# Attention maxima: one reduction over a head's first two score banks, and another bank order on odd heads

## The chip, the cores and the metric

The kernel runs on one core of a Trainium2 chip. The metric is device time in microseconds (us) of one execution, lower is better. Times of repeated runs are given by their median.

## The reference

One layer of a backbone for 256 context tokens and 1024 latent tokens, width 1024, in float32. Only its attention matters here. There are 8 query heads of width 128 and 2 key/value heads, so 4 query heads share one key/value head. Latent queries see the 512 cached context keys and the 1024 latent keys in one softmax:

```python
def one_block(qi):
    s = jnp.einsum('bqkgd,bskd->bkgqs', qi, k).astype(jnp.float32) * scale
    p = jax.nn.softmax(s, axis=-1).astype(v.dtype)
    return jnp.einsum('bkgqs,bskd->bqkgd', p, v)
```

`qi` is a block of 128 queries. The softmax needs the maximum over the 1536 scores of each query and head. The rest of the layer (modulation, projections, a pooling branch, merge, a mixture of experts, the final norm) is untouched by the change.

## The kernel before

The latent attention is split into 16 units, one for each of 8 blocks of 128 queries times 2 key/value heads (`units`, `over_units`). Units 1 to 6 and 9 to 14 run in hardware loops of two units each; units 0, 7, 8 and 15 are written out. The engines run their own in-order programs and meet through semaphores.

Scores. A head g (0 to 3) of a unit has 1536 scores per query: three banks of PSUM of 512 columns. TensorE's `head` (L1447 to L1469) computes bank b = 0, 1, 2 in this order, each with three matmuls (high and low parts of keys and queries, L1467 to L1469); the third raises `a_scored` by one. An even head lies in PSUM banks 0 to 2, an odd head in banks 1 to 3 (`scores_at`; in unit 0 the odd heads lie in banks 4 to 6). `keys_at(g, b)` says in which bank of the head's three the key block b goes: even heads 0, 1, 2, odd heads 2, 0, 1. Ahead of block b = 1, TensorE waits until ScalarE's exp of the head before is done, since the banks overlap. The text calls the three banks of a head the first, second and third in the order in which TensorE fills them.

Maxima. VectorE's `head` (L1991 to L2002) reduces each bank as soon as it is complete: a maximum of the first (L1995), of the second (L1997), the larger of the two (L1998), a maximum of the third (L2000), and nmax (L2001), the larger one times the negative scale. `own.step` makes VectorE wait for the instruction's own completion before the next one. ScalarE's exp (L1769) waits for nmax and turns the 1536 scores into `prob`, in the order in which they lie in PSUM.

Probabilities times values, for the unit before (w, while x is scored). TensorE's `block_` (L1488 to L1501) handles 12 chunks of 128 keys, three for each g: four transposes per chunk (L1498) into one of three PSUM buffers (chunk c uses buffer c % 3), after the buffer was released by VectorE's `pT_lo` of chunk c - 3 (`a_t_lo`), and then the values of chunk c - 3 (L1481, L1482, L1484; L1484 needs pT_lo of its chunk). ScalarE copies each transposed chunk (L1775, pT_hi), VectorE takes the remainder (L2007, pT_lo). `k = keys_at(h, c // 4) + c % 4 * P` finds a chunk in `prob`.

Order of work. TensorE: `block_(w, g)`, then `head(x, g + 1)`, for g = 0 to 3; after g = 3 comes head 0 of the next unit and `tail(w)` (four transposes for the row of 1/sum, L1512, and the values of chunks 9 to 11). VectorE, for each g: `low(w, 3g + 1)`, `head(x, g + 1)`, `low(w, 3g + 2)`, `low(w, 3g + 3)`; head 0 of the next unit takes the place of head 4. In unit 7 `v_low` follows for the second key/value head, and behind unit 8 the weights of the merge are split. GpSimd prepares q_hi and q_lo of the next unit.

Of the kernel before, what the change touches and what calls it, by code (L numbers as in the profile page):

```python
# [8 lines left out]
ALU = mybir.AluOpType  # L9
ACT = mybir.ActivationFunctionType  # L10
AX = mybir.AxisListType
# [42 lines left out]
class Tally:  # L54
# [5 lines left out]
    def step(self, ins):  # L60

        ins.then_inc(self.sem, 1)
        self.n += 1
        self.eng.wait_ge(self.sem, self.extra + self.n)
# [9 lines left out]
def build(nc, io, last_block=99):  # L74
    with ExitStack() as ctx:
# [14 lines left out]
        psum = ctx.enter_context(nc.psum_tensor("psum", [P, 4096], F32))  # L90
# [4 lines left out]
        def small(name, shape):  # L95
            n = 4 * int(np.prod(shape[1:]))
            small_at[0] += (n + 31) // 32 * 32
            return at(name, shape, F32, small_at[0] - (n + 31) // 32 * 32)
# [11 lines left out]
        q_row = [small(f"q_row{j}", [P, 2, GRP]) for j in range(2)]  # L110
# [5 lines left out]
        rmax = small("rmax", [P, 4])  # L116
        nmax = small("nmax", [P, 2, GRP])
# [53 lines left out]
        s = {}  # L171
# [845 lines left out]
        def latent(u, kv):  # L1017

            qt = u - 8 * kv
            return Unit(u, kv, (qt + CTX_TILES) * P, None, LAT_KEYS, CTX)  # L1020
# [11 lines left out]
        def banks_scored(x, g):  # L1032
            return 12 * x.u + 3 * g
# [4 lines left out]
        def over_units(eng, prologue, step, epilogue, own=None, per=0, merge_weights=lambda: None):  # L1038

            prologue()  # L1040
            for kv in range(KV):
                with eng.Fori(0, 3) as i:
                    if own:
                        own.enter(i, per)
                    for r in (1, 2):
                        w, x, n = (latent(2 * i + 8 * kv + r + d, kv)._replace(par=(r + d) % 2) for d in (-1, 0, 1))
                        step(w, x, n)
                    if own:
                        own.leave(3)
                for u in ((7, 8) if kv == 0 else (15,)):  # L1050
                    step(units[u - 1], units[u], units[u + 1] if u < 15 else None, second=(u == 7))
                if kv == 0:
                    merge_weights()
            epilogue(units[15])

        def first_unit(x):
            return isinstance(x.u, int) and x.u == 0

        def scores_at(x, g):

            return g % 2 * (2048 if first_unit(x) else 512)

        def keys_at(g, b):

            return 512 * ((b + 2) % 3 if g % 2 else b)

        def split_rows(kv, g):

# [48 lines left out]
        o = 0  # L1117
# [92 lines left out]
        with nc.Block() as block:  # L1210
# [235 lines left out]
            def _(pe):  # L1446
                def head(x, g):  # L1447

                    if g == 0:
                        pe.wait_ge(s["a_q_lo_r"], x.u + 1)  # L1450
                        if not first_unit(x):
                            pe.wait_ge(s["a_q_row"], x.u)
                    if not first_unit(x):
                        if g == 1:
                            pe.wait_ge(s["a_row"], x.u)
                        pe.wait_ge(s["a_exped"], 4 * x.u + g - 1)
                    elif g == 1:
                        pe.wait_ge(s["c_gate1"], 1)
                    elif g:
                        pe.wait_ge(s["a_exped"], g - 1)  # L1460
                    for b in range(3):
                        if b == 1 and not first_unit(x):
                            pe.wait_ge(s["a_exped"], 4 * x.u + g)
                        o = scores_at(x, g) + keys_at(g, b)
                        o = psum[:, o:o + 512]
                        k = slice(x.key0 + 512 * b, x.key0 + 512 * (b + 1))
                        pe.matmul(o, q_hi[x.par][:, g, :], kT_hi[:, x.kv, k], start=True, stop=False)  # L1467
                        pe.matmul(o, q_hi[x.par][:, g, :], kT_lo[:, x.kv, k], start=False, stop=False)  # L1468
                        pe.matmul(o, q_lo[x.par][:, g, :], kT_hi[:, x.kv, k], start=False, stop=True).then_inc(s["a_scored"], 1)  # L1469
# [18 lines left out]
                def block_(x, g):  # L1488

                    if g == 0:  # L1490
                        pe.wait_ge(s["a_exped"], 4 * x.u + 4)
                    for c in chunks(x, g):
                        b = c % 3
                        pe.wait_ge(s[f"a_t_lo{b}"], uses(x, g))
                        for h in range(GRP):
                            o = TP + 512 * b + h * P
                            k = keys_at(h, c // 4) + c % 4 * P
                            mm = pe.transpose(psum[:, o:o + P], prob[x.par][:, h, k:k + P], ident[:])  # L1498
                        mm.then_inc(s[f"a_turned{b}"], 1)
                        if c >= 3:  # L1500
                            values(x, c - 3)  # L1501
# [486 lines left out]
            def _(dve):  # L1988
                own = Tally(dve, s["a_dve_c"])

                def head(x, g):  # L1991

                    at_ = lambda b: psum[:, scores_at(x, g) + keys_at(g, b):scores_at(x, g) + keys_at(g, b) + 512]
                    dve.wait_ge(s["a_scored"], banks_scored(x, g) + 1)
                    nc.vector.reduce_max(rmax[:, 0:1], at_(0), AX.X)  # L1995
                    dve.wait_ge(s["a_scored"], banks_scored(x, g) + 2)
                    own.step(nc.vector.reduce_max(rmax[:, 1:2], at_(1), AX.X))  # L1997
                    own.step(nc.vector.tensor_tensor(rmax[:, 3:4], rmax[:, 0:1], rmax[:, 1:2], ALU.max))  # L1998
                    dve.wait_ge(s["a_scored"], banks_scored(x, g) + 3)
                    own.step(nc.vector.reduce_max(rmax[:, 2:3], at_(2), AX.X))  # L2000
                    nc.vector.scalar_tensor_tensor(nmax[:, x.par, g:g + 1], rmax[:, 2:3], rmax[:, 3:4], q_row[x.par][:, 1, g:g + 1],  # L2001
                                                   ALU.max, ALU.mult).then_inc(s["a_neg_max"], 1)  # L2002

                def low(x, c):
# [22 lines left out]
                def step(w, x, n, second=False):  # L2027
                    for g in range(GRP):
                        low(w, 3 * g + 1)
                        if g < GRP - 1:  # L2030
                            head(x, g + 1)
                        elif n is not None:
                            head(n, 0)
                        low(w, 3 * g + 2)
                        if g < GRP - 1:
                            low(w, 3 * g + 3)
                        if second:
                            v_low(1, g)
                    inverse_sums(x)
                    out(w)  # L2040
                    low(x, 0)

                def prologue():
                    head(units[0], 0)
                    for g in range(GRP):
                        if g < GRP - 1:
                            head(units[0], g + 1)
                        v_low(0, g)
                    inverse_sums(units[0])
                    head(units[1], 0)  # L2050
                    low(units[0], 0)
# [19 lines left out]
                dve.wait_ge(s["a_q_hi_r"], 1)  # L2071
                nc.vector.tensor_tensor(q_lo[0][:], qT[:, 0:GRP, CTX:CTX + P], q_hi[0][:], ALU.subtract).then_inc(s["a_q_lo_r"], 1)  # L2072
                own.step(nc.vector.tensor_copy(q_row[0][:], q_tab[:, CTX_TILES, 0, :, :]))
                over_units(dve, prologue, step, epilogue, own, 24, merge_weights=merge_weights)
                own = Tally(dve, s["r_dve_c"])
                tt, ts = nc.vector.tensor_tensor, nc.vector.tensor_scalar
                dve.wait_ge(s["a_pv_out"], 17)
# [165 lines left out]
                for c in range(2):  # L2243
                    x = by_expert[:].rearrange("p t g e -> p t (g e)")
# [103 lines left out]
                own = Tally(dve, s["f_dve_c"])  # L2348
# [134 lines left out]
```

## Time and profile before

| | |
|---|---|
| three timed runs | 1657.57, 1659.3, 1660.28 us (median 1659.3) |
| profiled execution | 1655.22 us, its span 1653.4 us |
| granted TensorE clock, mean | 0.966 |
| TensorE matmul busy | 1542.7 us (93%) |
| VectorE busy | 981.2 us (59%) |
| ScalarE busy | 645.2 us (39%) |
| GpSimd busy | 293.2 us (18%) |

Names in the profile: PE is TensorE (PEld its weight loads), DVE is VectorE, ACT is ScalarE, POOL is GpSimd. A row of the timeline gives start, duration, engine, line, operation and tiles; an idle time ahead of it and what ended it stand in brackets. The end of a matmul is its start plus its duration, and is modelled. The latent attention runs from 575.6 to about 950 us.

### The profile page before, as it was taken

The numbers are of one execution on the slowest core, as the hardware profiler recorded it, in microseconds if no ns is written. First come the engines' busy times: TensorE is split into PE (matmuls) and PEld (weight loads), VectorE is DVE, ScalarE is ACT, GpSimd is POOL, SyncE is SP. The second block draws the span as 40 slices with busy tenths as digits, with TensorE's granted clock in tenths as the row PEclk, the third lists the DMA queues.
The fourth block names the chain that finished last, engine by engine and source line by source line (L and its number), as shares of the span: only waits on it lengthen the run. The fifth ranks groups of instructions, "written<-read, shape, count | busy, mean of one in ns | idle before, by whom it ended". The sixth has DMA issues, their size and how long they took to land.

```text
span 1653.4 us, 22244 instructions
## 1 busy us (share of the span) xinstructions
PE 1542.7 (93%) x8277; PEld 1284.7 (78%) x8277; DVE 981.2 (59%) x1457; ACT 645.2 (39%) x874; POOL 293.2 (18%) x229
## 2 busy tenths in 40 slices
PE   4899999999998889999999999999997599999975
PEld 3688888788887668887888887887886488888852
DVE  6488533045544377778777754334455677677727
ACT  6122121221113465666556621112222166766723
POOL 1021111123224100001000000000000134555420
PEclk9899999999999999999999999999998599999997
DMA  9135344220001010003000034326003369999965
GB/s 381 72 129 209 141 171 152 115 83 25 25 29 61 14 61 1 0 0 140 30 0 0 33 131 170 112 74 226 39 39 140 116 203 281 270 268 274 239 150 221
DMA packets 52731, 199.44 MB, mean 121 GB/s; under 512 B 8506, under 2 KB 17578, under 8 KB 41280
## 3 DMA queue, kind: packets, MB, share of 16 engines
q1 hardware_dynamic: 42432, 173.36, 28.9%
q0 software_dynamic: 10240, 25.28, 7.6%
q8 instruction: 39, 0.64, 0.2%
q14 instruction: 20, 0.16, 0.0%
HBM read 157.03 MB, written 44.63 MB: 122 GB/s over the span
## 4 chain that ended last, share of the span: by engine, by line
PE 42%; DVE 8%; DMA 6%; ACT 4%; issue 3%; POOL 1%; SPq 1%; DVEq 0%; POOLq 0%; ACTq 0%
PE psum L1542 8%; PE psum L1672 4%; PE psum L1498 4%; PE psum L1612 4%; PE psum L1693 3%; DMA xg<-h2d,x_row 3%; PE psum L1676 2%; PE psum L1621 2%; PE psum L1484 2%; PE psum L1481 2%; PE psum L1482 2%; PE psum L1467 2%; PE psum L1469 2%; PE psum L1468 2%; ACT prob L1769 2%
## 5 line engine op out<-in xcount | busy, mean ns | idle before, releaser
L351 PE MATMUL psum<-h_hi,w_hi 128*128 128x512 f32 (+1 forms) x768 | 198.3, 367 | 9.1 <-DVE h_lo L772 5.5
L351 PE MATMUL psum<-h_lo,w_hi 128*128 128x512 f32 (+1 forms) x768 | 193.9, 361 | 0.0
L351 PE MATMUL psum<-h_hi,w_lo 128*128 128x512 f32 (+1 forms) x768 | 192.9, 360 | 0.0
L2007 DVE TENSOR_TENSOR pT_lo<-psum,pT_hi 128x512 fp32r<-128x512 f32 x192 | 126.3, 686 | 55.2 <-ACT pT_hi L1775 55.0
L351 PEld LDWEIGHTS psum<-h_hi,w_hi 128*128 128x128 f32 x768 | 129.7, 191 | 33.3 <-issue 10.6
L351 PEld LDWEIGHTS psum<-h_lo,w_hi 128*128 128x128 f32 x768 | 129.3, 190 | 23.1
L351 PEld LDWEIGHTS psum<-h_hi,w_lo 128*128 128x128 f32 x768 | 128.8, 190 | 23.1
L669 POOL TENSOR_TENSOR w_lo<-w_raw,w_hi 128x1024 fp32r<-128x1024 f32 x32 | 79.7, 2493 | 358.6 <-ACT w_hi L525 358.6
L1775 ACT CAST pT_hi<-psum 128x512 fp32r<-128x512 f32 x192 | 104.5, 588 | 84.2 <-PE psum L1498 84.0
L810 DVE SCALAR_TENSOR_TENSOR ada_junk<-adaT,cs_rows 128x1024 f32<-128x1024 f32 x64 | 84.6, 1322 | 66.5 <-DMA adaT<-in_w_adaT 63.3
L1769 ACT ACTIVATE prob<-psum,nmax,q_row 128x1536 f32<-128x1536 f32 x64 | 104.6, 1634 | 32.5 <-DVE nmax L2001 32.5
L1498 PEld LDWEIGHTS psum<-ident,prob 128*128 128x128 f32 x768 | 91.0, 141 | 31.5 <-DVE pT_lo L2007 15.5
L1498 PE MATMUL psum<-ident,prob 128*128 128x128 f32 x768 | 112.0, 275 | 3.2 <-DVE pT_lo L2007 2.8
L1672 PE MATMUL psum<-xT,gu_hi 128*128 128x432 f32 x512 | 111.4, 371 | 2.2 <-DVE xT L2286 2.2
L1672 PEld LDWEIGHTS psum<-xT,gu_hi 128*128 128x128 f32 x512 | 97.0, 194 | 6.7 <-issue 2.5
L1481 PE MATMUL psum<-pT_hi,v_hi 128*128 128x512 f32 x192 | 88.7, 462 | 0.0
L1467 PE MATMUL psum<-kT_hi,q_hi 128*128 128x512 f32 x192 | 78.4, 408 | 6.9 <-DVE q_lo L2072 3.5
L2290 DVE TENSOR_TENSOR gu_lo<-gu_raw,gu_hi 128x2048 fp32r<-128x2048 f32 x32 | 73.3, 2294 | 19.3 <-ACT gu_hi L1902 19.1
L1469 PE MATMUL psum<-kT_hi,q_lo 128*128 128x512 f32 x192 | 76.6, 399 | 0.0
L1484 PE MATMUL psum<-pT_lo,v_hi 128*128 128x512 f32 x192 | 76.0, 396 | 0.1
L1468 PE MATMUL psum<-kT_lo,q_hi 128*128 128x512 f32 x192 | 75.8, 395 | 0.0
L1482 PE MATMUL psum<-pT_hi,v_lo 128*128 128x512 f32 x192 | 75.3, 392 | 0.0
(359 smaller groups left out, 2896.6 us busy)
## 6 DMA issues: line engine op xcount, KB each, us to landing
gu_raw<-in_w_gu SPq DMA_DIRECT2D x32, 1024.0 KB, 5.8
w_raw<-in_w_in SPq DMA_DIRECT2D x16, 1024.0 KB, 4.8
adaT<-in_w_adaT SPq DMA_DIRECT2D x16, 1024.0 KB, 6.1
dn_raw<-in_w_dn SPq DMA_DIRECT2D x16, 1024.0 KB
gates<-gst SPq DMA_DIRECT2D x14, 640.0 KB, 3.1
y_sum<-stage SPq DMA_DIRECT2D x12, 512.0 KB, 5.0
xt<-in_x SPq DMA_DIRECT2D x10, 512.0 KB, 6.9
merged<-gates SPq DMA_DIRECT2D x8, 640.0 KB, 3.9
```

The source lines that it names most:

```text
L351: mm = pe.matmul(psum[:, par_sets[j] + g:par_sets[j] + g + w], a[j][:, k, :], b[:, k, g:g + w], start=(k == 0 and a is w_hi and b is h_hi) ...
L1467: pe.matmul(o, q_hi[x.par][:, g, :], kT_hi[:, x.kv, k], start=True, stop=False)
L1468: pe.matmul(o, q_hi[x.par][:, g, :], kT_lo[:, x.kv, k], start=False, stop=False)
L1469: pe.matmul(o, q_lo[x.par][:, g, :], kT_hi[:, x.kv, k], start=False, stop=True).then_inc(s["a_scored"], 1)
L1481: pe.matmul(o, v_hi[v], pT_hi[b][g % 2][:], start=(c == 0), stop=False)
L1482: pe.matmul(o, v_lo[v], pT_hi[b][g % 2][:], start=False, stop=False)
L1484: mm = pe.matmul(o, v_hi[v], pT_lo[b][g % 2][:], start=False, stop=last)
L1498: mm = pe.transpose(psum[:, o:o + P], prob[x.par][:, h, k:k + P], ident[:])
L1542: mm = pe.matmul(psum[:, o + g:o + g + w], a[:, k, :], b[:, k, g:g + w], start=(k == 0 and a is w_h and b is a_hi), stop=(k == depth - 1 a ...
L1672: pe.matmul(psum[:, GU_PS[c][h]:GU_PS[c][h] + 4 * T], gu_hi[q][:, c, k, h * P:(h + 1) * P], xT[q][:, k, :], start=(k == 0), stop=False)
L1769: nc.scalar.activation(prob[x.par][:, g, 0:x.keys], psum[:, scores_at(x, g):scores_at(x, g) + x.keys], ACT.Exp, bias=nmax[:, x.par, g:g + ...
L2007: nc.vector.tensor_tensor(pT_lo[b][g % 2][:], psum[:, TP + 512 * b:TP + 512 * b + 512], pT_hi[b][g % 2][:], ALU.subtract).then_inc(s[f"a_t ...
```

## The change

`keys_at` swaps two banks of odd heads: key blocks 0, 1, 2 now go to banks 2, 1, 0 of the head's three. So the first two blocks that TensorE completes lie next to each other in PSUM on every head (banks 0 and 1 of an even head, 2 and 1 of an odd one). VectorE's `head` then waits once for both, takes their maximum with one reduction over 1024 columns, waits for the third and reduces it as before. The small maximum of two columns is gone. The results alternate between two pairs of columns of `rmax`, by the head's parity. The count of VectorE's own waits per two units falls from 24 to 16.

```diff
--- before.py
+++ after.py
@@ -1062,7 +1062,7 @@
 
         def keys_at(g, b):
 
-            return 512 * ((b + 2) % 3 if g % 2 else b)
+            return 512 * (2 - b if g % 2 else b)
 
         def split_rows(kv, g):
 
@@ -1991,14 +1991,13 @@
                 def head(x, g):
 
                     at_ = lambda b: psum[:, scores_at(x, g) + keys_at(g, b):scores_at(x, g) + keys_at(g, b) + 512]
-                    dve.wait_ge(s["a_scored"], banks_scored(x, g) + 1)
-                    nc.vector.reduce_max(rmax[:, 0:1], at_(0), AX.X)
+                    o = scores_at(x, g) + 512 * (g % 2)
+                    both = psum[:, o:o + 1024]
                     dve.wait_ge(s["a_scored"], banks_scored(x, g) + 2)
-                    own.step(nc.vector.reduce_max(rmax[:, 1:2], at_(1), AX.X))
-                    own.step(nc.vector.tensor_tensor(rmax[:, 3:4], rmax[:, 0:1], rmax[:, 1:2], ALU.max))
+                    own.step(nc.vector.reduce_max(rmax[:, 2 * (g % 2) + 1:2 * (g % 2) + 2], both, AX.X))
                     dve.wait_ge(s["a_scored"], banks_scored(x, g) + 3)
-                    own.step(nc.vector.reduce_max(rmax[:, 2:3], at_(2), AX.X))
-                    nc.vector.scalar_tensor_tensor(nmax[:, x.par, g:g + 1], rmax[:, 2:3], rmax[:, 3:4], q_row[x.par][:, 1, g:g + 1],
+                    own.step(nc.vector.reduce_max(rmax[:, 2 * (g % 2):2 * (g % 2) + 1], at_(2), AX.X))
+                    nc.vector.scalar_tensor_tensor(nmax[:, x.par, g:g + 1], rmax[:, 2 * (g % 2):2 * (g % 2) + 1], rmax[:, 2 * (g % 2) + 1:2 * (g % 2) + 2], q_row[x.par][:, 1, g:g + 1],
                                                    ALU.max, ALU.mult).then_inc(s["a_neg_max"], 1)
 
                 def low(x, c):
@@ -2071,7 +2070,7 @@
                 dve.wait_ge(s["a_q_hi_r"], 1)
                 nc.vector.tensor_tensor(q_lo[0][:], qT[:, 0:GRP, CTX:CTX + P], q_hi[0][:], ALU.subtract).then_inc(s["a_q_lo_r"], 1)
                 own.step(nc.vector.tensor_copy(q_row[0][:], q_tab[:, CTX_TILES, 0, :, :]))
-                over_units(dve, prologue, step, epilogue, own, 24, merge_weights=merge_weights)
+                over_units(dve, prologue, step, epilogue, own, 16, merge_weights=merge_weights)
                 own = Tally(dve, s["r_dve_c"])
                 tt, ts = nc.vector.tensor_tensor, nc.vector.tensor_scalar
                 dve.wait_ge(s["a_pv_out"], 17)
```

## Rows read from the trace of the kernel before

**Rows 1.** The page: its first line

```profile
span 1653.4 us, 22244 instructions
```

**Rows 2.** Busy times by stretch, with granted clock (after POOL), DMA share and GB/s

```profile
601.00:950.00 349.00, 346.66 (x1910) 283.59 (x1910) 271.87 (x517) 213.92 (x332) 29.52 (x43) 1.00 0.06 24
```

**Rows 3.** Chain of waits, unit at 800 us: start us, us, what

```profile
804.00 0.23 PE psum L1469
804.23 0.44 PE psum L1498 x4
...
806.50 0.50 PE psum L1498 x4
```

**Rows 4.** Timeline, VectorE and ScalarE, head 1 of that unit: start us, us, engine, line

```profile
803.14 0.68 DVE L1995 TENSOR_REDUCE rmax<-psum 128x1 f32<-128x512 f32 x1
803.74 0.68 DVE L1997 TENSOR_REDUCE rmax<-psum 128x1 f32<-128x512 f32 x1
804.46 0.16 DVE L1998 TENSOR_TENSOR rmax<-rmax 128x1 f32<-128x1 f32 x1
804.74 0.69 DVE L2000 TENSOR_REDUCE rmax<-psum 128x1 f32<-128x512 f32 x1
805.47 0.22 DVE L2001 SCALAR_TENSOR_TENSOR nmax<-rmax,q_row 128x1 f32<-128x1 f32 x1
805.60 1.28 DVE L2007 TENSOR_TENSOR pT_lo<-psum,pT_hi 128x512 fp32r<-128x512 f32 x2
805.72 1.63 ACT L1769 ACTIVATE prob<-psum,nmax,q_row 128x1536 f32<-128x1536 f32 x1 [0.43 <-DVE nmax L2001]
```

**Rows 5.** Timeline, TensorE, the same head: bank 2's last matmul, a load that waits

```profile
803.15 0.39 PE L1469 MATMUL psum<-kT_hi,q_lo 128*128 128x512 f32 x1
...
806.34 0.42 PEld L1498 LDWEIGHTS psum<-ident,prob 128*128 128x128 f32 x4 [0.28 <-DVE pT_lo L2007]
```

**Rows 6.** Timeline, heads 2, 3 and the next unit's head 0

```profile
808.56 0.68 DVE L1995 TENSOR_REDUCE rmax<-psum 128x1 f32<-128x512 f32 x1
808.68 0.39 PE L1469 MATMUL psum<-kT_hi,q_lo 128*128 128x512 f32 x1
...
813.98 0.68 DVE L1995 TENSOR_REDUCE rmax<-psum 128x1 f32<-128x512 f32 x1
814.15 0.39 PE L1469 MATMUL psum<-kT_hi,q_lo 128*128 128x512 f32 x1
815.30 0.47 DVE L1998 TENSOR_TENSOR rmax<-rmax 128x1 f32<-128x1 f32 x1
...
819.72 0.68 DVE L1995 TENSOR_REDUCE rmax<-psum 128x1 f32<-128x512 f32 x1
819.84 0.39 PE L1469 MATMUL psum<-kT_hi,q_lo 128*128 128x512 f32 x1
```

**Rows 7.** Timeline, TensorE, the tail of that unit

```profile
822.92 0.19 PEld L1484 LDWEIGHTS psum<-pT_lo,v_hi 128*128 128x128 f32 x1 [0.15 <-DVE pT_lo L2007]
823.02 0.39 PE L1484 MATMUL psum<-pT_lo,v_hi 128*128 128x512 f32 x1
```

**Rows 8.** Groups of VectorE by line and form: busy us, mean ns

```profile
L2148 DVE TENSOR_TENSOR h<-psum,gt_row 128x1024 f32<-128x1024 f32 x10 | 12.3, 1225 | 55.2 <-PE psum L1621 55.2
L2000 DVE TENSOR_REDUCE rmax<-psum 128x1 f32<-128x512 f32 x64 | 44.3, 692 | 7.3 <-PE psum L1469 0.9
```

**Rows 9.** Timeline of the opening, unit 0: a bank's end and a waiting reduction

```profile
580.56 0.40 PE L1469 MATMUL psum<-kT_hi,q_lo 128*128 128x512 f32 x1
580.99 0.69 DVE L1997 TENSOR_REDUCE rmax<-psum 128x1 f32<-128x512 f32 x1
```

**Rows 10.** Timeline in unit 7, head 3: the second bank and the first reduction

```profile
744.80 0.40 PE L1469 MATMUL psum<-kT_hi,q_lo 128*128 128x512 f32 x1
745.09 0.68 DVE L1995 TENSOR_REDUCE rmax<-psum 128x1 f32<-128x512 f32 x1
```

**Rows 11.** Timeline of TensorE, the longest wait inside unit 1

```profile
600.86 0.66 PE L1498 MATMUL psum<-ident,prob 128*128 128x128 f32 x4 [0.94 <-DVE pT_lo L2007]
```

## The prediction

> **What bounds the kernel now.** I read the table of stretches first. Between 601 and 950 us, where the attention of 15 of the 16 units runs, TensorE is busy for 346.66 of 349.00 us at a granted clock of 1.00, VectorE for 271.87 and ScalarE for 213.92 [rows 2]. So TensorE is the bound of this stage, and a saving on VectorE counts only as far as it shortens a wait of TensorE. Next the chain of waits between 800 and 824 us: it stays on TensorE, but a group of four transposes (L1498) that mostly takes 0.44 us takes 0.50 at 806.50 [rows 3]. The timeline shows why: the group's weight load sat idle for 0.28 us until VectorE had written pT_lo (L2007) [rows 5]. That load waits for `low(w, 3g+2)`, which VectorE issues behind `head(x, g+1)`. The maxima thus sit ahead of something that TensorE already waits for, with almost no slack.
>
> **What is removed and added.** In head 1 of the unit at 803 us VectorE starts the first reduction at 803.14, the second at 803.74, the small maximum at 804.46, the third reduction at 804.74, nmax at 805.47, pT_lo at 805.60; TensorE's load follows at 806.34, which is 0.74 behind pT_lo's start [rows 4, 5]. From first to third reduction: 804.74 - 803.14 = 1.60 us. The change puts one reduction of 128x1024 there. No such reduction is in the trace. Nearest is a tensor_tensor that reads 128x1024 from PSUM, also over two banks, in 1225 ns [rows 8]; it is the lower bound too, as nothing of that size on VectorE is quicker there. The upper bound is two separate reductions, 2 x 0.68 = 1.36 us. Overlapped as they are now, the two take 0.60 + 0.68 = 1.28 [rows 4], and one instruction saves the second's fixed part. I take 1.22. Behind it stays the pause ahead of the third reduction, 804.74 - (804.46 + 0.16) = 0.12 us [rows 4]. New distance: 1.34, so 0.26 us less of VectorE's time per head, 64 x 0.26 = 17 us of busy time in all.
>
> **What the change adds is a later start.** Today the first reduction waits for one bank, the new one for two. TensorE finishes the second bank of head 1 at 803.15 + 0.39 = 803.54, when the first reduction has been running for 0.40 us [rows 4, 5]. In head 2 it is 809.07 against 808.56 (0.51), in head 3 814.54 against 813.98 (0.56), in head 0 of the next unit 820.23 against 819.72 (0.51) [rows 6]. The 0.26 saved is less than the 0.40 to 0.56 lost. From a bank's end to a reduction that waits for it I take 0.04 us: a bank ended at 580.96 and the reduction began at 580.99 [rows 9]. Bounds for it are 0.03 and, for a wait that needs a separate instruction, the 0.12 above.
>
> Queued behind the longer wait on VectorE are the third reduction, nmax, and pT_lo of chunks 3g+2 and 3g+3. ScalarE's exp waits for nmax, TensorE for pT_lo. The other edits have one answer. The swapped order on odd heads only exchanges two banks of equal work; the transposes follow through `keys_at`, and TensorE's wait for the previous exp still stands ahead of bank b = 1. The number of matmuls, transposes and DMAs is the same, and no queue is passed. The small maximum goes (160 ns, and once per unit 0.47 at 815.30, when GpSimd's q_lo runs beside it) [rows 6]; that 0.30 is credited below.
>
> **The sum of one head.** Measured from the end of the second bank (b2), TensorE's load comes at 0.04 (wait) + 1.22 (reduction) + 0.12 (pause) + 0.73 (third reduction to nmax) + 0.13 (nmax to pT_lo) + 0.74 (to the load) = 2.98 us. From the load to the end of its group 0.66 (806.34 to 807.00) [rows 3, 5], then three matmuls of values and the six of the next head's two banks, 9 x 0.23 = 2.06 [rows 3]. The next b2 comes 5.70 us behind this one. This is a closed ring through VectorE and TensorE, so the delay repeats. TensorE alone would need 3 x 0.44 + 18 x 0.23 = 5.44 to 5.46.
>
> The same rule gives the steps of before: the load is 803.14 + 3.20 = 806.34, and the ring 3.20 + 0.66 + 2.06 = 5.92 behind the first reduction, less the 0.40 by which that starts early, is 5.52; measured from 803.54 to 809.07 is 5.53. For head 2 it gives 5.92 - 0.51 = 5.41, so TensorE's own 5.46 should show, measured 5.47; for head 3, with GpSimd's 0.30, 5.92 - 0.56 + 0.30 = 5.66, measured 5.69 [rows 5, 6]. So the three steps take 16.69 now and 3 x 5.70 = 17.10 then: +0.41 us.
>
> The fourth step of a unit passes through the tail. Its last load for pT_lo comes at 822.92, 2.69 behind b2, and the matmul ends at 823.41, just as TensorE's own flow allows [rows 6, 7]. At 2.98 behind b2 it is late by 0.29, and nothing covers it. Per unit +0.41 + 0.29 = +0.70 us.
>
> Ten units run in this pattern (2 to 6 and 10 to 14): +7.0. The rest by the same rule: the opening and unit 1 +0.35; in unit 7 the v_low steps already hold the first reduction until 0.11 ahead of b2 (745.09 against 745.20) [rows 10], and there the shorter reduction gains, -0.2; unit 8 +0.5; unit 9, where the weights for the merge stand ahead, 0; unit 15 +0.75. Sum +8.4 us.
>
> **From the profile to the forecast.** The profiled execution took 1655.2 us, of which 1653.4 are its span [rows 1]; with the change 1663.6. The median of the three timed runs, 1659.3, lies 4.1 above it, so for the median I forecast 1659.3 + 8.4 = 1667.7 us, 0.5% slower. What follows 950 us is released by the end of attention and moves with it.
>
> **A rule weighed.** VectorE is busy for 271.87 of 349.00 us (78%) in this stage, and TensorE waits for it [rows 2, 5]. The Trainium skill (Perfetto Trace Analysis, section Optimizing Scalar/DVE Operations) says two things: grouping into larger operations pays when the engine is saturated; when it isn't, but causes bubbles elsewhere, splitting instructions may finish the work sooner. By the first the change would end as rival (a), by the second as the sum above; the trace, in which the second bank comes 0.40 to 0.56 us after the first reduction starts [rows 4 to 6], agrees with the second.
>
> **The rivals.**
> (a) Faster. The shorter VectorE work acts and the later start doesn't. Place: VectorE's way from exp back to nmax. From exp's start at 805.72 to the next first reduction at 808.56 are 2.84 us and from a first reduction to exp 2.58 (803.14 to 805.72), together 5.42, about as long as TensorE's step [rows 4, 6]; with the change 5.16. If the banks came early enough, the steps would shrink to 5.46, 5.46, 5.46 against 16.69: -0.31 per unit, some -4 to -5 us, 1655. It decides from the point where b2 lies ahead of VectorE's free time. Against it: b2 is later by 0.40 to 0.56 in nearly all heads. Chance 0.09. (The rule of the Trainium skill on grouping, from Perfetto Trace Analysis, section Optimizing Scalar/DVE Operations, would give this outcome.)
> (b) Nothing measurable. The late load costs less than 0.66 to the group's end, because part of it is filled from the queue: at 0.44 the three steps lose 0.66 less than I said, and the change ends between -2 and +3 us: 1657 to 1662.5. For it: the stalled group at 806.50 shows only 0.06 more on the chain. Against: the rule above gives the three measured steps within 0.03. Chance 0.11.
> (c) Slower than the sum. The two-bank reduction takes the upper bound 1.36, or each wait 0.12: +0.08 to +0.22 on every ring, over some 55 rings +4 to +12: 1672 to 1680. Chance 0.12.
> (d) The forecast, +5 to +12 us, 1664 to 1672: 0.68.
> That the change doesn't do what it says is not open: the reduction covers the same 1024 scores. A drop of the granted clock is a small part of (c): a wait of 0.94 us at 600.86 left it at 1.00 afterwards, and the new ones are 0.5 or less [rows 2, 11].
>
> **The numbers.** A change of about 0.2% (3.3 us) is what a measurement can tell from none. Faster by more: 0.09; within: 0.12; slower: 0.79. The range reaches from the inner part of (b) to the middle of (c): 1660.5 to 1676. It leaves out (a), the rest of (b) and the top of (c), together about 0.2.
>
> **What would show it.** Right: L1995, L1997 and L1998 are gone, one reduction of 128x1024 at about 1.22 us; its start follows each bank-2 end by some 0.04 us, with VectorE's idle time put down to L1469; TensorE's loads L1498 and L1484 wait longer for pT_lo; steps from b2 to b2 of 5.70 in heads 1 to 3, a unit of 23.3 to 23.5 us instead of 22.6 to 22.8; the stages before 575 and behind 950 us unchanged in length. Wrong: idle time of TensorE ahead of L1498 that shrinks (then a), steps of 5.46 to 5.55 with late reductions (b), a reduction of 1.3 us or more (c).

## The result, and the profile after

The changed kernel takes 1667.13 us (median of 11 runs, 1662.48 to 1671.94), the kernel before 1659.3 us (11 runs, 1652.73 to 1662.14). The ratio, formed over all runs, is 1.0057 with a 95% interval of 1.0044 to 1.007: slower. The two medians alone would give 1.0047, as the medians differ by 7.8 us. Forecast were 1667.7 us, with a range of 1660.5 to 1676.

The page of the changed kernel, its first two lines and two groups:

```profile
span 1665.8 us, 22020 instructions
PE 1551.7 (93%) x8277; PEld 1285.1 (77%) x8277; DVE 965.1 (58%) x1329; ACT 646.2 (39%) x874; POOL 303.0 (18%) x229
L1997 DVE TENSOR_REDUCE rmax<-psum 128x1 f32<-128x1024 f32 x64 | 78.4, 1224 | 27.8 <-PE psum L1469 27.6
L1498 PEld LDWEIGHTS psum<-ident,prob 128*128 128x128 f32 x768 | 89.6, 140 | 38.0 <-DVE pT_lo L2006 22.5
```

VectorE's busy time fell from 981.2 to 965.1 us, and the new reduction takes 1224 ns. But 27.6 us of idle time now stand ahead of it, ended by the scores (L1469), and the idle time of TensorE's weight loads (L1498) that pT_lo ended is 22.5 us; on the page of before it was 15.5.

Busy times in the same stretch as [rows 2] (PE, PEld, DVE, ACT, POOL, granted clock, DMA share, GB/s):

```profile
601.00:950.00 349.00, 345.75 (x1856) 274.43 (x1855) 253.94 (x393) 206.63 (x322) 29.48 (x43) 1.00 0.06 24
```

The stretch has 1856 matmuls and transposes where it had 1910: TensorE gets through less in the same 349 us, at the same clock. Its busy time hardly shows it (345.75 against 346.66), the count does.

The timeline of head 1 and the start of head 2 in the same unit as [rows 4, 5]:

```profile
806.65 0.40 PE L1469 MATMUL psum<-kT_hi,q_lo 128*128 128x512 f32 x1
807.09 1.23 DVE L1997 TENSOR_REDUCE rmax<-psum 128x1 f32<-128x1024 f32 x1 [0.35 <-PE psum L1469]
808.43 0.69 DVE L1999 TENSOR_REDUCE rmax<-psum 128x1 f32<-128x512 f32 x1
809.16 0.22 DVE L2000 SCALAR_TENSOR_TENSOR nmax<-rmax,q_row 128x1 f32<-128x1 f32 x1
809.29 1.28 DVE L2006 TENSOR_TENSOR pT_lo<-psum,pT_hi 128x512 fp32r<-128x512 f32 x2
...
812.38 0.39 PE L1469 MATMUL psum<-kT_hi,q_lo 128*128 128x512 f32 x1
812.80 1.23 DVE L1997 TENSOR_REDUCE rmax<-psum 128x1 f32<-128x1024 f32 x1 [0.47 <-PE psum L1469]
```

The second bank is complete at 806.65 + 0.40 = 807.05, and the reduction starts at 807.09, 0.04 later. In head 2 it is 812.77 and 812.80. The loads that wait for pT_lo, that of the transposes and, in the next unit's tail, the last one of the values, answer to [rows 5, 7]:

```profile
810.03 0.42 PEld L1498 LDWEIGHTS psum<-ident,prob 128*128 128x128 f32 x4 [0.46 <-DVE pT_lo L2006]
...
827.18 0.19 PEld L1484 LDWEIGHTS psum<-pT_lo,v_hi 128*128 128x128 f32 x1 [0.45 <-DVE pT_lo L2006]
```

The first comes 2.98 us behind its second bank (810.03 - 807.05), and was 2.80 there before (806.34 - 803.54). The second comes at 827.18, 2.98 behind the bank that ends at 824.20. Forecast was 2.98 for both. The table of waits between 601 and 930 us (total us, times, longest) has for the changed kernel

```profile
DVE rmax L1997 <- PE psum L1469: 23.1, 53, 0.5
PEld psum L1498 <- DVE pT_lo L2006: 19.9, 42, 1.3
PEld psum L1484 <- DVE pT_lo L2006: 6.1, 14, 0.5
```

and for the kernel before

```profile
PEld psum L1498 <- DVE pT_lo L2007: 13.4, 41, 1.5
PEld psum L1484 <- DVE pT_lo L2007: 1.6, 8, 0.5
```

**How much of it is the attention.** I measure it from the end of the second bank of unit 0's head 0 to that of unit 15's head 3. The two matmuls that end it are, in the changed kernel and then in the kernel before:

```profile
575.41 0.63 PE L1469 MATMUL psum<-kT_hi,q_lo 128*128 128x512 f32 x1
...
935.20 0.39 PE L1469 MATMUL psum<-kT_hi,q_lo 128*128 128x512 f32 x1
```

```profile
576.94 0.63 PE L1469 MATMUL psum<-kT_hi,q_lo 128*128 128x512 f32 x1
...
927.53 0.40 PE L1469 MATMUL psum<-kT_hi,q_lo 128*128 128x512 f32 x1
```

That is 935.59 - 576.04 = 359.55 us against 927.93 - 577.57 = 350.36: +9.2 us. The profiled executions differ by more, 1667.6 against 1655.2. The other 3.2 us are a sum of both signs: the output projection (L1621) takes 142.3 us against 135.9, +6.4, and what lies ahead of the attention, between the two stages and behind them is 3.2 us shorter. The granted clock in the output projection differed between the two executions (changed kernel, then before, stretches equally far behind the attention within a microsecond):

```profile
1150.00:1165.00 15.00, 12.16 (x49) 11.39 (x50) 8.17 (x17) 5.25 (x9) 0.00 (x0) 0.55 0.44 175
```

```profile
1142.00:1157.00 15.00, 12.22 (x65) 10.49 (x65) 9.82 (x19) 5.61 (x9) 0.00 (x0) 0.78 0.51 201
```

The mean granted clock is 0.55 here and 0.78 there. In a second profile of the changed kernel (experiment 7) the output projection takes 135.6 us with an attention of 359.9, so this part is no effect of the change. That execution took 1661.4 us, +6.2 against before, with +9.5 in the attention and -3.3 outside it. So outside the attention single executions differ by a few us either way, and the effect is best read from the attention alone.

### The profile page after: what moved, and what is told of

The parts are those of the page before. It is cut to its first block, busy times and chain, and to the rows that moved or that the text cites. A ratio compares the mean times of both kernels' runs of the same rounds, so it can differ in the third digit from the quotient of the medians.

```text
span 1665.8 us, 22020 instructions
## 1 busy us (share of the span) xinstructions
PE 1551.7 (93%) x8277; PEld 1285.1 (77%) x8277; DVE 965.1 (58%) x1329; ACT 646.2 (39%) x874; POOL 303.0 (18%) x229
## 4 chain that ended last, share of the span: by engine, by line
PE 48%; DVE 6%; DMA 6%; issue 2%; ACT 2%; POOL 1%; SPq 1%; POOLq 0%; DVEq 0%; ACTq 0%
PE psum L1542 8%; PE psum L1498 5%; PE psum L1672 4%; PE psum L1693 4%; PE psum L1612 4%; DMA xg<-h2d,x_row 3%; PE psum L1484 3%; PE psum L1467 3%; PE psum L1469 2%; PE psum L1676 2%; PE psum L1468 2%; PE psum L1481 2%; PE psum L1482 2%; PE psum L1621 2%; PE psum L1582 1%
## 5 line engine op out<-in xcount | busy, mean ns | idle before, releaser
L1498 PEld LDWEIGHTS psum<-ident,prob 128*128 128x128 f32 x768 | 89.6, 140 | 38.0 <-DVE pT_lo L2006 22.5
L1498 PE MATMUL psum<-ident,prob 128*128 128x128 f32 x768 | 112.7, 276 | 3.6 <-DVE pT_lo L2006 2.0
L1997 DVE TENSOR_REDUCE rmax<-psum 128x1 f32<-128x1024 f32 x64 | 78.4, 1224 | 27.8 <-PE psum L1469 27.6
L1403 POOL DMA_INDIRECT y_sum<-yst,y_row x32 | 74.5, 2329 | 28.3 <-POOL y_row L1401 28.3
L1469 PE MATMUL psum<-kT_hi,q_lo 128*128 128x512 f32 x192 | 76.4, 398 | 0.0
```

## The experiments

All steps are differences between the ends of second banks, of heads 1, 2, 3 of unit 10 and head 0 of unit 11; they are good to 0.01 or 0.02 us. The fourth step (head 0 to head 1) goes through the tail; it is given once inside the hardware loop's body and once where the loop turns, that is, where TensorE goes from the end of the body back to its start. "Attention" is measured as above. Us throughout.

| kernel | 1 to 2 | 2 to 3 | 3 to 0 | 0 to 1 | with a turn | attention |
|---|---|---|---|---|---|---|
| before | 5.53 | 5.47 | 5.69 | 5.89 | 6.18 | 350.36 |
| changed | 5.72 | 5.71 | 5.72 | 6.20 | 6.47 | 359.55 |
| 1 bank order alone | 5.52 | 5.47 | 5.69 | 5.90 | 6.16 | 350.29 |
| 2 late start alone | 5.99 | 5.98 | 5.96 | 6.45 | 6.73 | 374.36 |
| 3 last two merged | 5.58 | 5.58 | 5.58 | 6.06 | 6.36 | 353.70 |
| 4 small maximum behind | 5.49 | 5.44 | 5.46 | 5.89 | 5.89 | 342.67 |
| 5 pT_lo first | 6.21 | 5.75 | 5.77 | 5.90 | 5.89 | 363.89 |
| 6 pT_lo first in the tail | 5.71 | 5.72 | 5.71 | 5.89 | 5.89 | 355.25 |
| 7 changed, again | 5.72 | 5.72 | 5.71 | 6.19 | 6.47 | 359.89 |

### 1. The bank order alone

```diff
-            return 512 * ((b + 2) % 3 if g % 2 else b)
+            return 512 * (2 - b if g % 2 else b)
```

> The kernel before with only the bank order of odd heads changed (key blocks 0, 1, 2 to banks 2, 1, 0); the three reductions and the small maximum stay. My theory (the later start of the reduction is the cause): no change, within 0.2% of before, steps from second bank to second bank in a regular unit 5.5, 5.5, 5.7, 5.9 us as before. Rival (the bank order itself costs, by the exp or the transposes that touch other banks): all or part of the +0.57% appears here, steps up to 5.7.

Measured: ratio 1.0006 (0.999 to 1.0023), every step of the table within 0.02 us of before, attention 350.29 us against 350.36. Timeline of head 2 in unit 10, the first reduction, the second bank, and head 3's second bank:

```profile
812.06 0.68 DVE L1995 TENSOR_REDUCE rmax<-psum 128x1 f32<-128x512 f32 x1
812.18 0.39 PE L1469 MATMUL psum<-kT_hi,q_lo 128*128 128x512 f32 x1
...
817.65 0.39 PE L1469 MATMUL psum<-kT_hi,q_lo 128*128 128x512 f32 x1
```

The reduction starts at 812.06 and the bank ends at 812.57, 0.51 apart as in [rows 6]; the next ends 5.47 later. The order of the banks costs nothing; all of the loss is VectorE's part of the change.

### 2. The late start alone

```diff
-                    dve.wait_ge(s["a_scored"], banks_scored(x, g) + 1)
+                    dve.wait_ge(s["a_scored"], banks_scored(x, g) + 2)
                     nc.vector.reduce_max(rmax[:, 0:1], at_(0), AX.X)
-                    dve.wait_ge(s["a_scored"], banks_scored(x, g) + 2)
```

> The kernel before with one edit: the first reduction waits for the second bank too. Nothing is merged, no work is saved. My theory: the ring from second bank through VectorE to TensorE's transposes closes at 0.04 + 3.20 + 0.66 + 2.06 = 5.96 us in heads 1 to 3 and the tail's load comes 0.55 later than before; +1.76 us for a regular unit, about +24 us in all (ratio 1.0145). Rival (the wait is filled by slack of VectorE, which is idle 22% of the stage, and the changed kernel lost its time elsewhere): 0 to +3 us.

Measured: ratio 1.0166 (1.0138 to 1.0193), attention +24.0 us, unit +1.80 (0.46 + 0.51 + 0.27 + 0.56). VectorE does the same work as before. Its timeline, one head and the next head's first reduction:

```profile
823.26 0.69 DVE L1995 TENSOR_REDUCE rmax<-psum 128x1 f32<-128x512 f32 x1 [0.47 <-PE psum L1469]
824.86 0.69 DVE L1999 TENSOR_REDUCE rmax<-psum 128x1 f32<-128x512 f32 x1
825.59 0.22 DVE L2000 SCALAR_TENSOR_TENSOR nmax<-rmax,q_row 128x1 f32<-128x1 f32 x1
825.72 1.28 DVE L2006 TENSOR_TENSOR pT_lo<-psum,pT_hi 128x512 fp32r<-128x512 f32 x2
...
829.24 0.69 DVE L1995 TENSOR_REDUCE rmax<-psum 128x1 f32<-128x512 f32 x1 [0.47 <-PE psum L1469]
```

From 823.26 to 829.24 are 5.98 us, forecast 5.96. VectorE's idle time elsewhere did not absorb the wait: it now stands idle for 0.47 us ahead of the reduction, and every step grew. In every head of units 2 to 8 and 10 to 15 the first reduction starts 0.04 us behind the second bank. This is the cause of the changed kernel's loss, isolated. The merge (with the bank order, which costs nothing) gives back 374.36 - 359.55 = 14.8 us of it, the 0.26 us by which it shortens each ring.

### 3. The last two banks merged instead

```diff
+                    c = 2 * (g % 2)
+                    o = scores_at(x, g) + 512 * (1 - g % 2)
                     dve.wait_ge(s["a_scored"], banks_scored(x, g) + 1)
-                    nc.vector.reduce_max(rmax[:, 0:1], at_(0), AX.X)
-                    dve.wait_ge(s["a_scored"], banks_scored(x, g) + 2)
-                    own.step(nc.vector.reduce_max(rmax[:, 1:2], at_(1), AX.X))
-                    own.step(nc.vector.tensor_tensor(rmax[:, 3:4], rmax[:, 0:1], rmax[:, 1:2], ALU.max))
+                    nc.vector.reduce_max(rmax[:, c:c + 1], at_(0), AX.X)
                     dve.wait_ge(s["a_scored"], banks_scored(x, g) + 3)
-                    own.step(nc.vector.reduce_max(rmax[:, 2:3], at_(2), AX.X))
+                    own.step(nc.vector.reduce_max(rmax[:, c + 1:c + 2], psum[:, o:o + 1024], AX.X))
...
```

The lines left out give nmax the new columns and set VectorE's own waits per two units from 24 to 8. The bank order is that of before.

> The kernel before with another merge: the first bank is reduced alone as soon as it is there, the second and third (neighbours in PSUM in the old order already) by one reduction of 128x1024 behind the third. My theory: the reduction starts 0.73 us behind the second bank, nmax at 0.73 + 1.22 + 0.04 = 1.99, the load for the transposes at 1.99 + 0.13 + 0.74 = 2.86, ring 2.86 + 0.66 + 2.06 = 5.58; a regular unit +0.07 + 0.17 = +0.24 us, in all +2 to +3 us (ratio 1.001 to 1.002). It removes more VectorE time than the change did. Rival (VectorE's busy time is what counts): 4 us or more faster than before. Rival (a reduction over two banks is what costs): as slow as the changed kernel, +8 to +9 us.

Measured: ratio 1.0025 (1.0008 to 1.0042), attention +3.3 us, three steps of 5.58. Head 2 of unit 10:

```profile
813.19 0.68 DVE L1997 TENSOR_REDUCE rmax<-psum 128x1 f32<-128x512 f32 x1
813.31 0.39 PE L1469 MATMUL psum<-kT_hi,q_lo 128*128 128x512 f32 x1
814.42 1.22 DVE L1999 TENSOR_REDUCE rmax<-psum 128x1 f32<-128x1024 f32 x1 [0.55 <-PE psum L1469]
815.68 0.22 DVE L2000 SCALAR_TENSOR_TENSOR nmax<-rmax,q_row 128x1 f32<-128x1 f32 x1
815.82 1.28 DVE L2006 TENSOR_TENSOR pT_lo<-psum,pT_hi 128x512 fp32r<-128x512 f32 x2
```

The second bank ends at 813.70, the merged reduction starts at 814.42 (0.72 behind), nmax at 815.68 (1.98), pT_lo at 815.82 (2.12). The ring was sized within 0.02 us (5.58 to 5.60 over the units); the total of +3.3 lies a little above the forecast +2 to +3. VectorE is busy for 959.2 us on this kernel's page, 965.1 on the changed kernel's and 981.2 before, and the kernel is still slower than before; so VectorE's busy time isn't what counts. Nor is it the reading of two banks in one instruction, as this kernel does that too and is 5.9 us quicker than the changed one.

### 4. The small maximum moved behind the third reduction

```diff
+                    r = [rmax[:, 4 * (g % 2) + c:4 * (g % 2) + c + 1] for c in range(4)]
...
-                    own.step(nc.vector.reduce_max(rmax[:, 1:2], at_(1), AX.X))
-                    own.step(nc.vector.tensor_tensor(rmax[:, 3:4], rmax[:, 0:1], rmax[:, 1:2], ALU.max))
+                    own.count(nc.vector.reduce_max(r[1], at_(1), AX.X))
                     dve.wait_ge(s["a_scored"], banks_scored(x, g) + 3)
-                    own.step(nc.vector.reduce_max(rmax[:, 2:3], at_(2), AX.X))
+                    own.count(nc.vector.reduce_max(r[2], at_(2), AX.X))
+                    dve.wait_ge(own.sem, own.extra + own.n - 1)
+                    own.step(nc.vector.tensor_tensor(r[3], r[0], r[1], ALU.max))
...
```

`own.count` raises the semaphore without waiting; `rmax` has eight columns. So the edit also takes away VectorE's own wait between the second and the third reduction.

> The kernel before with the small maximum of the first two results moved behind the third reduction, so that it doesn't stand between the second and third; results in two sets of columns by parity. No reduction starts later. My theory: the third reduction starts 0.04 behind the third bank (0.73 behind the second), nmax some 0.83 behind that, the load at 2.43 behind the second bank, which is before TensorE asks for it at 2.51; steps 5.46, 5.46, 5.46, 5.9 instead of 5.53, 5.46, 5.68, 5.9; -0.3 us per regular unit, in all -3.5 to -5 us (ratio 0.997 to 0.998). Rival (TensorE's pitch alone bounds the stage in the kernel before): no change within 1 us.

Measured: ratio 0.9962 (0.9945 to 0.998): faster than both kernels. Median 1651.12 us where before has 1655.85 in the same comparison. Attention -7.7 us. Head 3 of unit 10 (the helper shifts the lines: L1474 is the last matmul of a bank, L2005 the third reduction, L2007 the small maximum, L2008 nmax, L2014 pT_lo):

```profile
810.48 0.39 PE L1474 MATMUL psum<-kT_hi,q_lo 128*128 128x512 f32 x1
811.59 0.69 DVE L2005 TENSOR_REDUCE rmax<-psum 128x1 f32<-128x512 f32 x1
812.20 0.15 DVE L2007 TENSOR_TENSOR rmax<-rmax 128x1 f32<-128x1 f32 x1
812.39 0.22 DVE L2008 SCALAR_TENSOR_TENSOR nmax<-rmax,q_row 128x1 f32<-128x1 f32 x1
812.52 1.28 DVE L2014 TENSOR_TENSOR pT_lo<-psum,pT_hi 128x512 fp32r<-128x512 f32 x2
```

The second bank ends at 810.87; the third reduction starts 0.72 behind, nmax 1.52, pT_lo 1.65 behind. TensorE's loads are hardly ever late now (its waits between 601 and 920 us):

```profile
PEld psum L1503 <- DVE pT_lo L2014: 2.2, 2, 1.1
```

The steps of 5.44 to 5.49 are TensorE's own pitch. The direction was forecast, the size was not: -7.7 against -3.5 to -5. What moving the small maximum gives and what the missing wait gives weren't separated. In the four turns of the loop where the fourth step took 6.15 to 6.18 it takes 5.89 (-1.1 us in all), and from head 0 of unit 0 to head 2 of unit 1 the attention takes 24.55 us instead of 26.02 (-1.5); neither was in the sum, and what shortens the opening wasn't separated.

### 5. pT_lo ahead of the maxima in every step

```diff
                         low(w, 3 * g + 1)
+                        low(w, 3 * g + 2)
                         if g < GRP - 1:
                             head(x, g + 1)
                         elif n is not None:
                             head(n, 0)
-                        low(w, 3 * g + 2)
```

This is an edit of the changed kernel.

> The changed kernel, with VectorE's pT_lo of chunk 3g+2 moved ahead of the head's maxima in every step. TensorE's load no longer stands behind the late reductions. If only that path carries the delay (rival), the time falls to that of the kernel before or below it: steps 5.46. My theory has a second ring: exp, its read, the copy pT_hi and pT_lo take 2.84 us to the next reduction, now 2.84 + 0.61 = 3.45, and from the reduction to exp are 2.32; steps of 5.77 us, and 6.5 to 6.6 through the tail; slower than the changed kernel by up to 6 us (ratio to before 1.006 to 1.010), with TensorE's waits put down to ScalarE or to pT_lo of another chunk.

Measured: ratio 1.0097 (1.0067 to 1.0126), attention 363.9, which is 4.3 us more than the changed kernel. VectorE and ScalarE from head 3 of unit 10 to head 0 of unit 11:

```profile
824.51 1.29 DVE L2006 TENSOR_TENSOR pT_lo<-psum,pT_hi 128x512 fp32r<-128x512 f32 x2 [1.66 <-ACT pT_hi L1775]
825.71 1.22 DVE L1997 TENSOR_REDUCE rmax<-psum 128x1 f32<-128x1024 f32 x1
828.03 1.64 ACT L1769 ACTIVATE prob<-psum,nmax,q_row 128x1536 f32<-128x1536 f32 x1 [1.26 <-DVE nmax L2000]
830.26 1.29 DVE L2006 TENSOR_TENSOR pT_lo<-psum,pT_hi 128x512 fp32r<-128x512 f32 x2 [1.67 <-ACT pT_hi L1775]
831.47 1.21 DVE L1997 TENSOR_REDUCE rmax<-psum 128x1 f32<-128x1024 f32 x1
```

From reduction to exp 828.03 - 825.71 = 2.32 us, from exp to the next reduction 831.47 - 828.03 = 3.44: a ring of 5.76, forecast 5.77. The reduction starts 0.70 us behind the second bank in heads 2, 3 and 0 and 1.15 in head 1, so the wait for it no longer binds. In the changed kernel the loads of L1498 waited for pT_lo 42 times; now TensorE's loads wait for exp:

```profile
PEld psum L1467 <- ACT prob L1769: 26.2, 43, 1.8
PEld psum L1498 <- DVE pT_lo L2006: 0.5, 1, 0.5
```

So the wait for pT_lo is gone, but the time isn't back: the edit puts the second pT_lo into the way from exp to the next reduction, and that ring, 5.76 us, is longer than the changed kernel's 5.71. For heads 1 to 3 this run therefore doesn't show what the kernel takes without the wait; that the wait carries the loss is shown by experiments 2 and 4, which lengthen it and take it away (29.5 and 2.2 us ahead of these loads, 13.4 before), and for the tail by experiment 6. The place of one step was not as forecast: the tail's step is 5.90 and the one behind it 6.21, together 12.11, where I had put 6.5 to 6.6 and 5.77, or 12.3.

### 6. pT_lo ahead of the maxima in the tail's step alone

```diff
                         if g < GRP - 1:
                             head(x, g + 1)
-                        elif n is not None:
-                            head(n, 0)
-                        low(w, 3 * g + 2)
+                            low(w, 3 * g + 2)
+                        else:
+                            low(w, 3 * g + 2)
+                            if n is not None:
+                                head(n, 0)
```

Also an edit of the changed kernel.

> The changed kernel, with pT_lo of chunk 11 moved ahead of the maxima in the unit's last step alone. My theory: the tail's load is on time again, the fourth step falls from 6.19 to 5.9 us; head 0's reduction starts 0.09 instead of 0.04 behind the second bank; and the 0.27 us that TensorE loses at each turn of its loop (6.46 against 6.19) goes as well, since its queue then runs ahead through the branch, as it did when the small maximum was moved behind. In all -4 to -5 us against the changed kernel, ratio to before 1.002 to 1.004. Rival (the fourth step's cost is fixed by something else, as the row of 1/sum): as the changed kernel.

Measured: ratio 1.0026 (1.0007 to 1.0045), attention 355.25, -4.3 us against the changed kernel. pT_lo of chunks 10 and 11 together, the second bank of head 0, its reduction, and head 1's second bank, at a turn of the loop:

```profile
821.72 1.29 DVE L2006 TENSOR_TENSOR pT_lo<-psum,pT_hi 128x512 fp32r<-128x512 f32 x2 [1.07 <-ACT pT_hi L1775]
822.44 0.39 PE L1469 MATMUL psum<-kT_hi,q_lo 128*128 128x512 f32 x1
822.92 1.22 DVE L1997 TENSOR_REDUCE rmax<-psum 128x1 f32<-128x1024 f32 x1
...
828.32 0.40 PE L1469 MATMUL psum<-kT_hi,q_lo 128*128 128x512 f32 x1
```

The bank ends at 822.83 and the reduction starts at 822.92, 0.09 behind. The fourth step is 5.89 (828.72 - 822.83) at the turn as inside the loop. So the tail's part of the loss, 0.29 us a unit, came from this wait, and the rival, that something else in the tail sets this step, is out. The 0.27 us at each of the four turns, which the kernel before pays as well, went too; it is no part of the loss.

### 7. The changed kernel again

> The changed kernel itself, on the chip of the two others: its ratio to before should come out at 1.0057 within 0.15%; from the first second-bank end of the attention to the last 359.5 us.

Measured: ratio 1.0045 (1.0022 to 1.0067), attention 359.89 where 359.5 was expected, the same steps within 0.01 us; of the 0.3 us between the two executions 0.26 lie in unit 0. The trace repeats far better than the total time, whose runs here reach from 1660.19 to 1674.98.

## Why the prediction was right

- *What bounds the stage.* TensorE, with pT_lo behind the maxima as its only frequent wait. Experiments 2 and 4 move the time by +24 and -7.7 us by touching that one queue on VectorE.
- *The price of the reduction.* 1.22 us taken, 1224 ns measured. The upper bound of 1.36 didn't occur, and rival (c) rested mostly on it. Two readings behind the price were wrong, without harm to it. "No such reduction is in the trace" is false: the list of VectorE's groups by form for the kernel before has a reduction that reads 128x1024 from PSUM, and it would have settled the price:

```profile
L910 DVE TENSOR_REDUCE short_max<-psum 128x4 f32<-128x1024 f32 x4 | 4.9, 1225 | 16.4 <-PE psum L456 16.4
```

Nor is it so that nothing of that size is quicker: a tensor_scalar of 128x1024 (L780) takes 750 ns there. So 1.22 was no lower bound by the reason given.
- *The later start.* 0.04 us behind the bank taken, 0.04 measured; the upper bound of 0.12 didn't occur in the loops.
- *The ring.* 5.70 forecast, 5.71 to 5.73 measured in the regular units; the load came at 2.98, as forecast.
- *The tail.* +0.29 forecast; 5.89 became 6.20 and 6.18 became 6.47: +0.29 to +0.31.
- *The sum.* +8.4 in all forecast, +9.2 in the trace. A regular unit was put at +0.70 and takes +0.77 (units 10 to 14: 117.27 - 113.42 = 3.85 us): the term of the three steps was mis-sized, +0.41 for +0.46 in unit 10, as each step takes 0.01 to 0.02 us more than 5.70. Over the ten regular units that makes +7.7 for +7.0, nearly all of the difference. The other terms add up to +1.5 for +1.4, but by luck, since their errors cancel: opening and unit 1 +0.2 for +0.35, unit 7 0.0 for -0.2, unit 8 +0.3 for +0.5, unit 9 +0.3 for nothing, unit 15 +0.6 for +0.75. The gain expected in unit 7 is there (its last two steps are 0.43 us shorter), but so is a loss of 0.45 in its first two. It is luck too that the measured median lies only 0.6 us from the forecast: the ratio's interval puts the change at +7 to +12 us on 1659.3.
- *Rival (a)*, VectorE's saved work acts. The Trainium skill (Perfetto Trace Analysis, section Optimizing Scalar/DVE Operations) has both rules: grouping can pay if the engine is saturated, and splitting may if it isn't but causes bubbles on other engines. The trace agrees with the second: grouping put 27.6 us of idle time ahead of the reduction on VectorE, and the idle time of TensorE's loads that pT_lo ended grew from 15.5 to 22.5 us. The rival would have needed a VectorE that is free later than the second bank; in the changed kernel this was so at head 1 of units 1 and 9 only.
- *Rival (b)*, the late load costs less than 0.66: the chain of waits shows 0.65 from the load at 810.03 to the group's end, and the steps follow.

```profile
810.03 0.65 PE psum L1498 x4
```

- *The drop of the clock* didn't come: 1.00 between 601 and 950 us, as in [rows 2].

## What to carry to other kernels

Merging two instructions saves one fixed part (here, with the small maximum, 0.26 us) but delays the start until the last input is there. By this sum it pays where the engine becomes free less than that saving ahead of the last input. The two kernels show both sides: before, VectorE started mostly 0.40 to 0.56 us ahead of the second bank, and the changed kernel lost; in heads 2 and 3 of unit 7 and head 0 of unit 8 it started only 0.09 to 0.12 ahead, and there the steps became shorter (5.73 to 5.63, 5.96 to 5.63, 6.22 to 6.10). Look first for what is queued behind the merged instruction on its engine and who waits for that, and close the ring with the durations: a ring of 5.70 against a pitch of 5.46 repeats its loss in each turn. The better edit (experiment 4) took the same small instruction, and a wait, out of the way without making any reduction start later.

## What the runs showed of the hardware

- A turn of TensorE's hardware loop came with 0.26 to 0.30 us more where the last load ahead of it had waited for pT_lo (6.18 against 5.89 before, 6.47 against 6.20 changed, and in experiments 1 to 3), and with nothing where it hadn't (5.89 and 5.90 in experiments 4, 5 and 6). That its queue runs ahead through the branch when it isn't held is my reading; no run shows the queue itself.
- The pause between a reduction and the next one that waits for it and for a bank is 0.11 us in the hardware loops (808.43 - 807.09 - 1.23) and 0.03 in the units that are written out (738.19 - 736.93 - 1.23 in unit 7), where the changed kernel's steps are 5.62 to 5.64 us. In the loops the values waited for depend on the loop's index; that this makes the difference is my reading, as no run changes it alone.
- A group of four transposes whose load is late takes 0.65 us on the chain of waits (810.03), and 0.44 where the load is on time [rows 3].
- A maximum over 1024 columns from two banks of PSUM takes 1224 ns, over 512 columns 692 ns.
